# The gate spreading matmuls of a two-layer PEER trunk in the rounded float format, with three one-hot rows a token and another deal of the u tiles

## The chip, the cores and the metric

The kernel runs on one core of one Trainium2 chip. The metric is the device time of one execution in microseconds (us). The program is written out by hand for five engines that run side by side and meet at semaphores: PE (TensorE, matmuls), DVE (VectorE), ACT (ScalarE), POOL (GpSimd) and SP, which issues most DMAs.

## The reference, cut to what matters

The model has two layers. Each adds three sub-layers to a residual of 512 tokens by 1024: a mixer (gated DeltaNet and forgetting attention), a cross attention, and a PEER retrieval layer. The change lies in the last one alone:

```python
s1 = einsum('mhd,hnd->mhn', q[:, :, 0], sub_keys[0]); s2 = ...   # 8 heads, 128 keys a side
v1, i1 = top_k(s1, 16); v2, i2 = top_k(s2, 16)
cand_s = v1[..., :, None] + v2[..., None, :]                      # 256 candidates a head
top_s, top_pos = top_k(cand_s, 16)                                # 128 picks a token in all
idx = take_along_axis(i1 * 128 + i2, top_pos); gate = softmax(top_s)
act = gelu(einsum('mhkd,md->mhk', expert_u[idx], x))
y   = einsum('mhk,mhkd->md', act * gate, expert_v[idx])
```

There are 16384 experts, numbered by a high key and a low key of 128 values each.

## The kernel before, in words

Tokens stand in four blocks of 128 (t = 0 to 3). The experts are not gathered for three of the four blocks: the activations of all 16384 experts are computed, and the gates are laid out as a dense table in which all but the picked experts are zero. Block 0 is done by gathering, with DMAs, in the last stage.

**Stage S_PICK** is the one the change touches. Two kinds of work run in it side by side.

The first kind is the expert activations: 128 **u tiles** a layer, one for each high key. For tile n, SP loads `u_raw`, ACT copies it to the rounded format (`split_u`, L1079), POOL subtracts to get the low part (L1655), and PE runs `expert_acts`: 8 chunks of three matmuls of 128x128 weights by 512 columns, all in the rounded format (L447, L448, L449: high by high, high by low, low by high; the rounded format keeps fewer bits of a float, so a full value takes two parts). ACT applies gelu (L1083) and stores the result by a DMA. Two slots are used in turn, in PSUM too.

The second kind is the choice of experts, a chain on DVE. For each block t, DVE runs the **pick**: 16 top-16 searches over 128 keys (from L1458 on), 8 over 256 candidates, then it turns the positions into high and low keys (L1491 to L1497). ACT takes the exponential of the gates (L1131; L1115 for block 0), DVE normalises them (L1501 to L1512) and signals `picks_ready`. PE transposes the three rows (high key, low key, gate) of the 128 tokens (L795), ACT copies them to `pickT` (L1134), and then comes the **spread** of the block: 32 steps of four tokens. For each token, DVE writes two rows of 128 values as one-hot vectors over `iota`: one with the gate at the high key (L1522, is_equal and mult) and one with a 1 at the low key (L1523, is_equal). PE multiplies them, 128x128 weights by 128 columns in full float32 (L808), which gives the table of that token's gates, and ACT copies the four tables to `gstage` (L1146). `hot` is a ring of four sets of such rows, so DVE can be four steps ahead of PE; PSUM has two banks for the tables. Block 0 has a pick but no spread.

The order of PE's work is dealt out by hand: `U_FIRST` = 20 u tiles at the start; then for each of the blocks 1 to 3 `U_PICK` = 20 u tiles, with the wait for `picks_ready` and the transposes before the last of them, and `U_SPREAD` = 16 u tiles, each followed by two steps of the spread. ACT and DVE have loops of the same shape. ACT issues the exponential for a block when it is through with the u tiles before the last two of U_PICK. ACT also stores the table of the block before (`gates_store`) in four DMAs at the start of a U_PICK stretch.

After S_PICK comes S_PEER, which multiplies activations and gates and runs the second product; nothing in it is changed.

Of the kernel before, what the change touches and what calls it, by code (L numbers as in the profile page):

```python
# [19 lines left out]
P = 128  # L20
# [3 lines left out]
NT = SEQ // P  # L24
# [17 lines left out]
HOT = 4  # L42
HOTS = P // HOT
GATE_CHUNKS = 4
U_SPREAD = 16
U_PICK = 20
U_FIRST = NEXP_HI - (NT - 1) * (U_PICK + U_SPREAD)
NG = NT - 1
GATHERS = 4
N_SLOTS = P  # L50
HOTS_PER_U = HOTS // U_SPREAD
QUAD = 4
PAIR = 2 * QUAD

# [49 lines left out]
def trunk_kernel(nc, x, mem, weights, params, consts, keys, expert_u, expert_v, out):  # L104
    f32, u32 = mybir.dt.float32, mybir.dt.uint32
    ALU, ACT, AX = mybir.AluOpType, mybir.ActivationFunctionType, mybir.AxisListType
# [6 lines left out]
    with ctx:  # L113
# [19 lines left out]
        PS = ctx.enter_context(nc.psum_tensor("PS", [P, 8, 512], f32))  # L133
# [7 lines left out]
        iota = cst[:, CC["iota"]:CC["iota"] + P]  # L141
# [19 lines left out]
        def area(name, offset, *dims, dt=f32):  # L161

            n = int(np.prod(dims))
            assert offset + n <= ARENA, (name, offset, dims)
            return nc.alloc_sbuf_tensor_at(name, [P, *dims], dt, offset=base + 4 * offset)[:]

        def area_r(name, offset, *dims):
            return area(name, offset, *dims, dt=f32r)
# [78 lines left out]
        keys_sb = area("keys_sb", 16384, 16, P)  # L247
        scores = area("scores", 18432, NT, 16 * P)

        hot_own = area("hot", 8192, 2, 2, HOT * P)  # L250

        def hot(t, s):
            return hot_own[:, s] if s < 2 else scores[:, t, (s - 2) * 2 * HOT * P:(s - 1) * 2 * HOT * P].rearrange("p (k n) -> p k n", k=2)

        u_raw = area("u_raw", 10240, 2, DC * P)
        u_hi, u_lo = area_r("u_hi", 12288, 2, DC * P), area_r("u_lo", 14336, 2, DC * P)
        act_ring = area("act_ring", 16384, 2, SEQ)
# [23 lines left out]
        pickT = sb("pickT", [P, 3, P])  # L281
# [15 lines left out]
        def lsem(name):  # L297
# [27 lines left out]
        gate_diff, gate_exp, picks_ready, pickT_done, pickT_stored = (lsem("gate_diff"), lsem("gate_exp"), lsem("picks_ready"),  # L325
                                                                      lsem("pickT_done"), lsem("pickT_stored"))
        x_hi_ready, x_lo_ready = lsem("x_hi_ready"), lsem("x_lo_ready")
        w_hi_ready, w_lo_ready, w_used = lsem("w_hi_ready"), lsem("w_lo_ready"), lsem("w_used")
        hot_ready, spread_done, spread_stored = lsem("hot_ready"), lsem("spread_done"), lsem("spread_stored")
# [22 lines left out]
        def stage_end(eng, l, k):  # L352
            eng.drain().then_inc(stage_done, 1)
            eng.wait_ge(stage_done, 4 * (k + 1))
# [76 lines left out]
        def _(pe):  # L431
            mm = nc.tensor.matmul
# [70 lines left out]
            with nc.tensor.Fori(0, DEPTH) as l:  # L503
# [24 lines left out]
                for t in range(NT):  # L528
# [7 lines left out]
                    for e in range(t + 1):  # L536
                        lf_e = lf[:, e * FH:(e + 1) * FH]
                        last = mm(PS[0:FH, 4, t * P:(t + 1) * P], lf_e, tri if e == t else ones, start=e == 0, stop=e == t)
# [46 lines left out]
                for k in range(4, 4 * LEVELS):  # L585
                    t = k % 4
# [186 lines left out]
                def expert_acts(n, slot):  # L773
                    pe.wait_ge(uhi_ready, n + 3)
                    pe.wait_ge(ulo_ready, n + 3)
                    pe.wait_ge(gelu_done, n + 1)
                    for c in range(DC):
                        cs = slice(c * P, (c + 1) * P)
                        last = parts_product(PS[:, slot, :], u_hi[:, slot, cs], u_lo[:, slot, cs], h_hi[:, c, :], h_lo[:, c, :],
                                             c == 0, c == DC - 1)  # L780
                    last.then_inc(act_done, 1)
# [5 lines left out]
                for t in range(NG):  # L787
                    u0 = U_FIRST + t * (U_PICK + U_SPREAD)
                    with nc.tensor.Fori(0, U_PICK // 2 - 1) as j:
                        for slot in range(2):  # L790
                            expert_acts(j * 2 + (u0 + slot), slot)
                    expert_acts(u0 + U_PICK - 2, 0)
                    pe.wait_ge(picks_ready, t + 1)
                    for k in range(3):
                        last = nc.tensor.transpose(PS[:, 4, k * P:(k + 1) * P], picked[:, k, :], ident)  # L795
                    last.then_inc(pickT_done, 1)
                    expert_acts(u0 + U_PICK - 1, 1)
                    with nc.tensor.Fori(0, U_SPREAD // 2) as j:
                        for slot in range(2):
                            expert_acts(j * 2 + (u0 + U_PICK + slot), slot)  # L800
                            for m in range(HOTS_PER_U):
                                ring = slot * HOTS_PER_U + m
                                step = j * (2 * HOTS_PER_U) + (t * HOTS + ring)
                                pe.wait_ge(hot_ready, step + 1)
                                pe.wait_ge(spread_stored, step + 1)
                                for e in range(HOT):
                                    es = slice(e * P, (e + 1) * P)
                                    last = mm(PS[:, 5 + ring % 2, es], hot(t + 1, ring % 4)[:, 1, es], hot(t + 1, ring % 4)[:, 0, es], start=True, stop=True)  # L808
                                last.then_inc(spread_done, 1)
                stage_end(pe, l, S_PICK)  # L810

                def expert_values(g, k, first, final):
# [27 lines left out]
        def _(act):  # L840
# [40 lines left out]
            with nc.scalar.Fori(0, DEPTH) as l:  # L881
# [210 lines left out]
                def acts_step(j, slot, first=False, final=False):  # L1092
                    if not final:
                        split_u(j * 2 + (slot + 2), j + 1, slot)
                    gelu_saved(j * 2 + slot, j, slot, first)
# [23 lines left out]
                for t in range(NG):  # L1119
                    j0 = (U_FIRST + t * (U_PICK + U_SPREAD)) // 2  # L1120
                    pairs = U_PICK // 2
                    if t:
                        with nc.scalar.Fori(0, GATE_CHUNKS) as j:
                            gates_store(t - 1, j)
                            for slot in range(2):
                                acts_step(j + j0, slot)
                    with nc.scalar.Fori(GATE_CHUNKS if t else 0, pairs - 1) as j:
                        for slot in range(2):
                            acts_step(j + j0, slot)
                    act.wait_ge(gate_diff, t + 2)  # L1130
                    fn(picked[:, 2, :], picked[:, 2, :], ACT.Exp).then_inc(gate_exp, 1)  # L1131
                    acts_step(pairs - 1 + j0, 0)
                    act.wait_ge(pickT_done, t + 1)
                    fn(pickT[:, 0:3, :].rearrange("p k n -> p (k n)"), PS[:, 4, 0:3 * P], ACT.Copy).then_inc(pickT_stored, 1)  # L1134
                    acts_step(pairs - 1 + j0, 1)
                    if t:
                        act.wait_ge(gates_out, 16 * GATE_CHUNKS * t)

                    def spread_pair(j, final=False):
                        for slot in range(2):  # L1140
                            acts_step(j + (j0 + pairs), slot, final=final)
                            for m in range(HOTS_PER_U):
                                ring = slot * HOTS_PER_U + m
                                step = j * (2 * HOTS_PER_U) + ring
                                act.wait_ge(spread_done, step + (t * HOTS + 5))
                                fn(gstage[:, :, bass.ds(step * HOT, HOT)],  # L1146
                                   PS[:, 5 + ring % 2, :].rearrange("p (e i) -> p i e", i=P), ACT.Copy).then_inc(spread_stored, 1)

                    last_pair = t == NG - 1
                    with nc.scalar.Fori(0, U_SPREAD // 2 - last_pair) as j:  # L1150
                        spread_pair(j)
                    if last_pair:
                        spread_pair(U_SPREAD // 2 - 1, final=True)
                    act.wait_ge(spread_stored, 2 + (t + 1) * HOTS)
                stage_end(act, l, S_PICK)
                with nc.scalar.Fori(0, NEXP_HI // PAIR) as g:
# [18 lines left out]
        def _(dve):  # L1175
# [52 lines left out]
            with nc.vector.Fori(0, DEPTH) as l:  # L1228
# [238 lines left out]
                for t in range(NT):  # L1467
# [45 lines left out]
                    dve.drain().then_inc(picks_ready, 1)  # L1513
                    dve.wait_ge(pickT_stored, t)

                    with v.Fori(0, HOTS // 4) as j:
                        for k in range(4):
                            dve.wait_ge(spread_done, j * 4 + ((t - 1) * HOTS + k + 1))
                            for e in range(HOT):
                                es = slice(e * P, (e + 1) * P)  # L1520
                                hi_key, lo_key, gate_col = (pickT[:, r, bass.ds(j * (4 * HOT) + k * HOT + e, 1)] for r in range(3))
                                v.tensor_scalar(hot(t, k)[:, 0, es], iota, hi_key, gate_col, ALU.is_equal, ALU.mult)  # L1522
                                last = v.tensor_scalar(hot(t, k)[:, 1, es], iota, lo_key, None, ALU.is_equal)  # L1523
                            last.then_inc(hot_ready, 1)
                stage_end(dve, l, S_PICK)
                v.tensor_copy(place_f[:], row_index[:])
# [217 lines left out]
```

## Time and profile before

| | us |
|---|---|
| median of 3 runs | 4652.38 |
| lowest, highest | 4649.85, 4658.05 |
| the profiled execution | 4654.71 |
| span of its instructions | 4652.9 |
| PE busy | 4295.0 (92%) |
| PE weight loads busy | 3504.9 (75%) |
| DVE busy | 2697.0 (58%) |
| POOL busy | 1963.6 (42%) |
| ACT busy | 1528.6 (33%) |
| mean granted TensorE clock | 0.924 of 2.4 GHz |

The busy time of a matmul is modelled and overlaps its neighbours', so the distance between starts is what a matmul costs. Weight loads (PEld) overlap matmuls. S_PICK runs from 993.6 us to about 1779 us in the first layer and again some 2321 us later in the second.

### The profile page before, as it was taken

To read this page: it belongs to the slowest core of one execution; us is meant where nothing else is said; L and a number is where in the kernel's file an instruction comes from. 1 tells how busy PE (TensorE), PEld (TensorE's weight loads), DVE (VectorE), ACT (ScalarE), POOL (GpSimd) and SP (SyncE) were. 2 spreads that over 40 slices of the span, in tenths; PEclk is the share of its full clock that TensorE was granted. 3 is DMA by queue.
4 is the path that set the end of the run, shared out by engine and by line. 5 is a ranking of instruction groups with operands and counts; after the bars stand their busy time and mean duration, and the time that the engine had idled before them with its cause. 6 is when DMAs were issued, how large, how long until landed. Compare 5 with 4: busy or idle time off the path is not lost.

```text
span 4652.9 us, 65532 instructions
## 1 busy us (share of the span) xinstructions
PE 4295.0 (92%) x20162; PEld 3504.9 (75%) x20162; DVE 2697.0 (58%) x5793; ACT 1528.6 (33%) x2418; POOL 1963.6 (42%) x1210
## 2 busy tenths in 40 slices
PE   6879888899999998999978798888999999999998
PEld 5738666688888887888756386666888888878887
DVE  4143622237586867888741436232475868678887
ACT  3311434333333333333333114343333333333332
POOL 3322033434343435777433210333343434367774
PEclk9967688999999999999988676889999999999999
DMA  3200011224353537999622000112243535379996
GB/s 117 90 0 1 28 73 73 84 73 145 126 198 125 201 122 268 343 339 333 253 92 90 0 1 28 73 73 91 73 145 124 201 122 202 120 285 343 337 341 244
DMA packets 218275, 695.15 MB, mean 149 GB/s; under 512 B 28032, under 2 KB 60800, under 8 KB 209936
## 3 DMA queue, kind: packets, MB, share of 16 engines
q1 hardware_dynamic: 132320, 448.83, 27.6%
q0 software_dynamic: 45888, 138.58, 7.8%
q10 hardware_dynamic: 39920, 105.92, 6.1%
q8 instruction: 76, 1.25, 0.1%
q14 instruction: 71, 0.58, 0.0%
HBM read 590.44 MB, written 102.79 MB: 149 GB/s over the span
## 4 chain that ended last, share of the span: by engine, by line
PE 63%; issue 23%; POOL 7%; DVE 3%; ACT 2%; DVEq 1%; ACTq 1%; POOLq 1%; DMA 0%
PE PS L447 16%; PE PS L448 16%; PE PS L449 16%; POOL u_lo L1655 6%; PE PS L499 2%; PE PS L808 1%; PE PS L489 1%; PE PS L629 1%; PE PS L628 1%; PE PS L593 1%; PE PS L579 1%; PE PS L723 1%; PE PS L623 1%; PE PS L618 1%; PE PS L656 1%
## 5 line engine op out<-in xcount | busy, mean ns | idle before, releaser
L1655 POOL TENSOR_TENSOR u_lo<-u_raw,u_hi 128x1024 fp32r<-128x1024 f32 x256 | 624.4, 2439 | 970.7 <-ACT u_hi L1079 970.7
L447 PE MATMUL PS<-h_hi,u_hi 128*128 128x512 f32 x2048 | 806.0, 394 | 2.4 <-POOL u_lo L1655 1.3
L448 PE MATMUL PS<-h_lo,u_hi 128*128 128x512 f32 x2048 | 797.3, 389 | 0.0
L449 PE MATMUL PS<-h_hi,u_lo 128*128 128x512 f32 x2048 | 797.2, 389 | 0.0
L1592 POOL TENSOR_TENSOR w_lo<-wring,w_hi 128x512 fp32r<-128x512 f32 (+1 forms) x352 | 459.2, 1309 | 619.9 <-ACT w_hi L864 616.9
L447 PE MATMUL PS<-v_hi,g_hi 128*128 128x512 f32 x1536 | 602.6, 392 | 22.8 <-DVE g_lo L1549 22.8
L448 PE MATMUL PS<-v_lo,g_hi 128*128 128x512 f32 x1536 | 601.6, 392 | 0.0
L449 PE MATMUL PS<-v_hi,g_lo 128*128 128x512 f32 x1536 | 601.2, 391 | 0.0
L1079 ACT ACTIVATE u_hi<-u_raw 128x1024 fp32r<-128x1024 f32 x256 | 271.1, 1060 | 949.1 <-PE PS L449 891.9
L1160 ACT ACTIVATE v_hi<-v_raw 128x1024 fp32r<-128x1024 f32 x256 | 271.6, 1061 | 568.6 <-PE PS L449 560.2
L1673 POOL DMA_INDIRECT v_row<-in_expert_v,row_index x256 | 382.6, 1495 | 167.6 <-DVE X L1559 110.0
L447 PEld LDWEIGHTS PS<-h_hi,u_hi 128*128 128x128 f32 x2048 | 384.8, 188 | 80.6 <-issue 4.0
L449 PEld LDWEIGHTS PS<-h_hi,u_lo 128*128 128x128 f32 x2048 | 384.4, 188 | 80.2
L448 PEld LDWEIGHTS PS<-h_lo,u_hi 128*128 128x128 f32 x2048 | 384.8, 188 | 76.2
L1667 POOL DMA_INDIRECT act<-acts_dram,act_index x256 | 392.4, 1533 | 108.0 <-issue 77.4
L864 ACT ACTIVATE w_hi<-wring 128x512 fp32r<-128x512 f32 (+1 forms) x352 | 215.2, 611 | 544.3 <-PE PS L449 476.7
L1559 DVE SCALAR_TENSOR_TENSOR X<-v_row,w,X 128x1024 f32<-128x1024 f32 x256 | 328.9, 1285 | 65.0 <-issue 44.9
L447 PEld LDWEIGHTS PS<-v_hi,g_hi 128*128 128x128 f32 x1536 | 290.9, 189 | 85.4 <-ACT v_hi L1160 15.3
L1553 DVE TENSOR_TENSOR v_lo<-v_raw,v_hi 128x1024 fp32r<-128x1024 f32 x256 | 313.4, 1224 | 71.5 <-ACT v_hi L1160 71.5
L449 PEld LDWEIGHTS PS<-v_hi,g_lo 128*128 128x128 f32 x1536 | 290.8, 189 | 61.0
L448 PEld LDWEIGHTS PS<-v_lo,g_hi 128*128 128x128 f32 x1536 | 290.9, 189 | 60.4
L1522 DVE TENSOR_SCALAR hot<-cst,pickT 128x128 f32<-128x128 f32 x384 | 222.0, 578 | 77.4 <-PE PS L808 47.4
(299 smaller groups left out, 7233.6 us busy)
## 6 DMA issues: line engine op xcount, KB each, us to landing
u_raw<-in_expert_u SPq DMA_DIRECT2D x256, 512.0 KB, 3.5
v_raw<-in_expert_v SPq DMA_DIRECT2D x256, 512.0 KB, 7.8
wring<-in_weights SPq DMA_DIRECT2D x44, 2048.0 KB, 7.8
acts_dram<-act_ring ACTq DMA_DIRECT2D x256, 256.0 KB, 2.1
saved<-acts_dram SPq DMA_DIRECT2D x64, 768.0 KB, 11.6
gates_dram<-gstage ACTq DMA_DIRECT2D x16, 2048.0 KB, 7.5
gates<-gates_dram SPq DMA_DIRECT2D x64, 512.0 KB, 6.2
crow_all<-crow_dram ACTq DMA_DIRECT2D x2, 2048.0 KB, 8.0
```

The costliest lines, as they stand in the source:

```text
L447: mm(bank_ap, a_hi, b_hi, start=first, stop=False)
L448: mm(bank_ap, a_hi, b_lo, start=False, stop=False)
L449: return mm(bank_ap, a_lo, b_hi, start=False, stop=final)
L1079: fn(u_hi[:, slot, :], u_raw[:, slot, :], ACT.Copy).then_inc(uhi_ready, 1)
L1160: fn(v_hi[:, k % QUAD, :], v_raw[:, k % QUAD, :], ACT.Copy).then_inc(vhi_ready, 1)
L1522: v.tensor_scalar(hot(t, k)[:, 0, es], iota, hi_key, gate_col, ALU.is_equal, ALU.mult)
L1553: v.tensor_tensor(v_lo[:, k % QUAD, :], v_raw[:, k % QUAD, :], v_hi[:, k % QUAD, :].bitcast(f32), ALU.subtract).then_inc(vlo_ready, 1)
L1559: v.scalar_tensor_tensor(X[:, 0, :], v_rows[r][:], w0[:, bass.ds(g * PAIR + k, 1)], X[:, 0, :], ALU.mult, ALU.add).then_inc(macs_done, 1)
L1592: g.tensor_tensor(w_lo[:, c % WCHUNKS, 0:cols], wring[:, s, c, 0:cols], w_hi[:, c % WCHUNKS, 0:cols].bitcast(f32), ALU.subtract).then_inc( ...
L1655: g.tensor_tensor(u_lo[:, slot, :], u_raw[:, slot, :], u_hi[:, slot, :].bitcast(f32), ALU.subtract).then_inc(ulo_ready, 1)
L1667: g.indirect_dma_start(act0[:, k:k + 1], None, acts_by_place, bass.IndirectOffsetOnAxis(act_index[:, k:k + 1], 0)).then_inc(act_gathered[h ...
L1673: g.indirect_dma_start(v_rows[k % GATHERS][:], None, value_rows, bass.IndirectOffsetOnAxis(row_index[:, k:k + 1], 0)).then_inc(row_gathere ...
```

## The change

- The one-hot rows are written in the rounded format (`area_r`), and the matmuls of L808 thereby run in it. A one-hot row is exact in it, a gate is not, so the gate is split in two parts: ACT writes the rounded gate to `gate_hi`, DVE subtracts it from the gate in `pickT` once a block, and a token now has **three rows**: the high part at the high key, the low part at the high key, and the 1 at the low key. DVE makes three instructions a token in place of two.
- PE runs two matmuls a token in the rounded format (both parts by the same one-hot weights, added up in PSUM) in place of one in full float32.
- The ring of `hot` has two sets in place of four, so DVE can be two steps ahead.
- The u tiles are dealt out anew: U_SPREAD 24 (was 16), U_PICK 14 (was 20), so U_FIRST is 14 (was 20). The spread runs in rounds of six u tiles with eight steps, which come 1, 1, 2, 1, 1, 2 behind the tiles.

```diff
-U_SPREAD = 16
-U_PICK = 20
+U_SPREAD = 24
+U_PICK = 14
+U_ROUND = 6
+STEPS_AFTER = (1, 1, 2, 1, 1, 2)
+STEPS_ROUND = sum(STEPS_AFTER)
 U_FIRST = NEXP_HI - (NT - 1) * (U_PICK + U_SPREAD)
...
-        hot_own = area("hot", 8192, 2, 2, HOT * P)
+        hot_own = area_r("hot", 8192, 3, HOT * P)
+        hot_by_block = [area_r(f"hot{t}", 18432 + t * 16 * P, 3, HOT * P) for t in range(NT)]
...
+            return hot_by_block[t] if s else hot_own
+
+        gate_hi = area_r("gate_hi", 18304, P)
...
-                    with nc.tensor.Fori(0, U_SPREAD // 2) as j:
-                        for slot in range(2):
-                            expert_acts(j * 2 + (u0 + U_PICK + slot), slot)
-                            for m in range(HOTS_PER_U):
...
+                    with nc.tensor.Fori(0, U_SPREAD // U_ROUND) as j:
+                        ring = 0
+                        for i in range(U_ROUND):
+                            expert_acts(j * U_ROUND + (u0 + U_PICK + i), i % 2)
+                            for _ in range(STEPS_AFTER[i]):
+                                step = j * STEPS_ROUND + (t * HOTS + ring)
+                                rows = hot(t + 1, ring % 2)
                                 pe.wait_ge(hot_ready, step + 1)
                                 pe.wait_ge(spread_stored, step + 1)
                                 for e in range(HOT):
                                     es = slice(e * P, (e + 1) * P)
-                                    last = mm(PS[:, 5 + ring % 2, es], hot(t + 1, ring % 4)[:, 1, es], hot(t + 1, ring % 4)[:, 0, es], start=True, stop=True)
+                                    mm(PS[:, 5 + ring % 2, es], rows[:, 2, es], rows[:, 0, es], start=True, stop=False)
+                                    last = mm(PS[:, 5 + ring % 2, es], rows[:, 2, es], rows[:, 1, es], start=False, stop=True)
                                 last.then_inc(spread_done, 1)
...
-                    fn(pickT[:, 0:3, :].rearrange("p k n -> p (k n)"), PS[:, 4, 0:3 * P], ACT.Copy).then_inc(pickT_stored, 1)
+                    fn(gate_hi[:], PS[:, 4, 2 * P:3 * P], ACT.Copy)
+                    fn(pickT[:, 0:3, :].rearrange("p k n -> p (k n)"), PS[:, 4, 0:3 * P], ACT.Copy)
+                    act.drain().then_inc(pickT_stored, 1)
...
+                    v.tensor_tensor(pickT[:, 2, :], pickT[:, 2, :], gate_hi.bitcast(f32), ALU.subtract)
+                    dve.drain()
                     with v.Fori(0, HOTS // 4) as j:
                         for k in range(4):
-                            dve.wait_ge(spread_done, j * 4 + ((t - 1) * HOTS + k + 1))
+                            dve.wait_ge(spread_done, j * 4 + ((t - 1) * HOTS + k + 3))
+                            rows = hot(t, k % 2)
                             for e in range(HOT):
...
+                                v.tensor_scalar(rows[:, 0, es], iota, pickT[:, 0, at], gate_hi[:, at].bitcast(f32), ALU.is_equal, ALU.mult)
+                                v.tensor_scalar(rows[:, 1, es], iota, pickT[:, 0, at], pickT[:, 2, at], ALU.is_equal, ALU.mult)
+                                last = v.tensor_scalar(rows[:, 2, es], iota, pickT[:, 1, at], None, ALU.is_equal)
                             last.then_inc(hot_ready, 1)
```

The loop of ACT is rewritten to the same rounds (`spread_round` in place of `spread_pair`), with the same work a step.

## Rows read from the trace of the kernel before

**Rows 1.** Busy time in two stretches of S_PICK: PE, PEld, DVE, ACT, POOL; then clock, DMA.

```profile
993.00:1140.00 147.00, 146.45 (x647) 121.23 (x647) 109.14 (x399) 46.41 (x57) 63.01 (x26) 1.00 0.40 136
1206.00:1328.00 122.00, 122.00 (x671) 105.79 (x670) 100.56 (x302) 45.96 (x68) 41.64 (x18) 1.00 0.34 113
```

**Rows 2.** Groups of PE by shape in 993 to 1780 us, with idle time before them.

```profile
L447 PE MATMUL PS<-h_hi,u_hi 128*128 128x512 f32 x1024 | 403.0, 394 | 1.3 <-POOL u_lo L1655 0.8 <-issue 0.6
L808 PE MATMUL PS<-hot 128*128 128x128 f32 x384 | 46.7, 275 | 0.0
```

**Rows 3.** Timeline of POOL: two u tiles in a row without spread steps.

```profile
1196.35 2.39 POOL L1655 TENSOR_TENSOR u_lo<-u_raw,u_hi 128x1024 fp32r<-128x1024 f32 x1 [3.05 <-ACT u_hi L1079]
1201.79 2.39 POOL L1655 TENSOR_TENSOR u_lo<-u_raw,u_hi 128x1024 fp32r<-128x1024 f32 x1 [3.05 <-ACT u_hi L1079]
```

**Rows 4.** Timeline: one u tile and its two steps in the spread.

```profile
1228.31 0.34 DVE L1522 TENSOR_SCALAR scores<-cst,pickT 128x128 f32<-128x128 f32 x1
1228.56 0.28 DVE L1523 TENSOR_SCALAR scores<-cst,pickT 128x128 f32<-128x128 f32 x1
1228.76 0.34 DVE L1522 TENSOR_SCALAR scores<-cst,pickT 128x128 f32<-128x128 f32 x1
...
1231.39 0.39 PE L449 MATMUL PS<-h_hi,u_lo 128*128 128x512 f32 x1
1232.87 2.56 DVE L1522 TENSOR_SCALAR hot<-cst,pickT 128x128 f32<-128x128 f32 x1 [1.31 <-PE PS L808]
...
1238.63 0.39 PE L449 MATMUL PS<-h_hi,u_lo 128*128 128x512 f32 x1
```

**Rows 5.** Timeline of DVE: where the four picks begin (L1458) and go on (L1501).

```profile
995.04 0.29 DVE L1458 MAX8 top<-scores 128x8 f32<-128x128 f32 x1 [102.16 <-ACTq L353]
...
1095.70 0.29 DVE L1501 TENSOR_REDUCE rsum<-picked 128x8 f32<-128x128 f32 x1 [23.38 <-ACT picked L1115]
...
1097.32 0.29 DVE L1458 MAX8 top<-scores 128x8 f32<-128x128 f32 x1
...
1204.50 0.29 DVE L1501 TENSOR_REDUCE rsum<-picked 128x8 f32<-128x128 f32 x1 [33.74 <-ACT picked L1131]
...
1318.35 0.28 DVE L1458 MAX8 top<-scores 128x8 f32<-128x128 f32 x1
...
1430.15 0.29 DVE L1501 TENSOR_REDUCE rsum<-picked 128x8 f32<-128x128 f32 x1 [29.86 <-ACT picked L1131]
...
1543.99 0.28 DVE L1458 MAX8 top<-scores 128x8 f32<-128x128 f32 x1
...
1655.90 0.29 DVE L1501 TENSOR_REDUCE rsum<-picked 128x8 f32<-128x128 f32 x1 [28.84 <-ACT picked L1131]
```

**Rows 6.** Timeline of PE: rounded matmuls of 16 columns, then of 256 columns.

```profile
205.44 0.26 PE L447 MATMUL PS<-w_hi,x_hi 128*128 128x16 f32 x1
...
209.46 0.26 PE L447 MATMUL PS<-w_hi,x_hi 128*128 128x16 f32 x1
...
696.80 0.28 PE L447 MATMUL PS<-mem_hi,w_hi 128*128 128x256 f32 x1
...
699.28 0.28 PE L447 MATMUL PS<-mem_hi,w_hi 128*128 128x256 f32 x1
```

**Rows 7.** Groups of DVE over the span: 1024 values at two rates.

```profile
L1553 DVE TENSOR_TENSOR v_lo<-v_raw,v_hi 128x1024 fp32r<-128x1024 f32 x256 | 313.4, 1224 | 71.5 <-ACT v_hi L1160 71.5
L1192 DVE TENSOR_SCALAR hn<-X,stats 128x1024 f32<-128x1024 f32 x24 | 17.4, 748 | 91.5 <-ACTq L353 69.1 <-ACT stats L852 22.4
```

**Rows 8.** Timeline: from the transposes of block 1 to its first one-hot row.

```profile
1205.90 0.49 PE L795 MATMUL PS<-cst,picked 128*128 128x128 f32 x3
...
1210.43 0.35 DVE L1522 TENSOR_SCALAR hot<-cst,pickT 128x128 f32<-128x128 f32 x1 [5.00 <-ACT pickT L1134]
```

**Rows 9.** Timeline and a window of PE behind a gap (columns as in rows 1).

```profile
1783.61 0.76 PE L447 MATMUL PS<-v_hi,g_hi 128*128 128x512 f32 x1 [4.53 <-DVE g_lo L1549]
...
1786.00:1788.00 2.00, 2.00 (x9) 1.58 (x8) 0.00 (x0) 0.00 (x0) 1.69 (x2) 0.79 0.48 173
```

More of the change, by code:

```diff
@@ L50 @@
 N_SLOTS = P
-HOTS_PER_U = HOTS // U_SPREAD
 QUAD = 4
@@ L248, in trunk_kernel @@
         scores = area("scores", 18432, NT, 16 * P)
-        hot_own = area("hot", 8192, 2, 2, HOT * P)
+        hot_own = area_r("hot", 8192, 3, HOT * P)
+        hot_by_block = [area_r(f"hot{t}", 18432 + t * 16 * P, 3, HOT * P) for t in range(NT)]
         def hot(t, s):
-            return hot_own[:, s] if s < 2 else scores[:, t, (s - 2) * 2 * HOT * P:(s - 1) * 2 * HOT * P].rearrange("p (k n) -> p k n", k=2)
+            return hot_by_block[t] if s else hot_own
+        gate_hi = area_r("gate_hi", 18304, P)
         u_raw = area("u_raw", 10240, 2, DC * P)
@@ L797, in _ @@
                     expert_acts(u0 + U_PICK - 1, 1)
-                    with nc.tensor.Fori(0, U_SPREAD // 2) as j:
-                        for slot in range(2):
-                            expert_acts(j * 2 + (u0 + U_PICK + slot), slot)
-                            for m in range(HOTS_PER_U):
-                                ring = slot * HOTS_PER_U + m
-                                step = j * (2 * HOTS_PER_U) + (t * HOTS + ring)
+                    with nc.tensor.Fori(0, U_SPREAD // U_ROUND) as j:
[5 more added lines that the diff above has]
+                                rows = hot(t + 1, ring % 2)
                                 pe.wait_ge(hot_ready, step + 1)
@@ L807, in _ @@
                                     es = slice(e * P, (e + 1) * P)
-                                    last = mm(PS[:, 5 + ring % 2, es], hot(t + 1, ring % 4)[:, 1, es], hot(t + 1, ring % 4)[:, 0, es], start=True, stop=True)
+                                    mm(PS[:, 5 + ring % 2, es], rows[:, 2, es], rows[:, 0, es], start=True, stop=False)
+                                    last = mm(PS[:, 5 + ring % 2, es], rows[:, 2, es], rows[:, 1, es], start=False, stop=True)
                                 last.then_inc(spread_done, 1)
+                                ring += 1
                 stage_end(pe, l, S_PICK)
@@ L1137, in _, with spread_round @@
                         act.wait_ge(gates_out, 16 * GATE_CHUNKS * t)
[L1139 to L1144, printed above, removed]
+                    def spread_round(j, final=False):
+                        ring = 0
+                        for i in range(U_ROUND):
+                            acts_step(j * (U_ROUND // 2) + (j0 + pairs + i // 2), i % 2, final=final and i >= U_ROUND - 2)
+                            for _ in range(STEPS_AFTER[i]):
+                                step = j * STEPS_ROUND + ring
                                 act.wait_ge(spread_done, step + (t * HOTS + 5))
@@ L1147, in spread_pair @@
                                    PS[:, 5 + ring % 2, :].rearrange("p (e i) -> p i e", i=P), ACT.Copy).then_inc(spread_stored, 1)
[L1149 to L1153, printed above, removed]
+                                ring += 1
+                    rounds = U_SPREAD // U_ROUND
+                    last_block = t == NG - 1
+                    with nc.scalar.Fori(0, rounds - last_block) as j:
+                        spread_round(j)
+                    if last_block:
+                        spread_round(rounds - 1, final=True)
                     act.wait_ge(spread_stored, 2 + (t + 1) * HOTS)
@@ L1514, in _ @@
                     dve.wait_ge(pickT_stored, t)
+                    v.tensor_tensor(pickT[:, 2, :], pickT[:, 2, :], gate_hi.bitcast(f32), ALU.subtract)
+                    dve.drain()
                     with v.Fori(0, HOTS // 4) as j:
                         for k in range(4):
-                            dve.wait_ge(spread_done, j * 4 + ((t - 1) * HOTS + k + 1))
+                            dve.wait_ge(spread_done, j * 4 + ((t - 1) * HOTS + k + 3))
+                            rows = hot(t, k % 2)
                             for e in range(HOT):
[L1520 to L1523, printed above, removed]
+                                es, at = slice(e * P, (e + 1) * P), bass.ds(j * (4 * HOT) + k * HOT + e, 1)
+                                v.tensor_scalar(rows[:, 0, es], iota, pickT[:, 0, at], gate_hi[:, at].bitcast(f32), ALU.is_equal, ALU.mult)
+                                v.tensor_scalar(rows[:, 1, es], iota, pickT[:, 0, at], pickT[:, 2, at], ALU.is_equal, ALU.mult)
+                                last = v.tensor_scalar(rows[:, 2, es], iota, pickT[:, 1, at], None, ALU.is_equal)
                             last.then_inc(hot_ready, 1)
```

## The prediction, made before the changed kernel was run

> **What bounds the kernel now.** I read the busy time by stretch first: in S_PICK PE is busy all of the time at full clock, in the stretch of u tiles and picks as well as in the spread, while DVE is busy 109 of 147 us and 101 of 122 us [rows 1]. PE's groups say the same: 1.3 us idle before the 1024 L447 matmuls of the u tiles in a layer, and none before the instructions of L808 [rows 2]. So this stage, some 785 us of each layer, is bound by PE, and PE's time in it is made of two prices. A u tile (24 matmuls) costs 5.44 us: that is the distance between two of POOL's subtractions when no spread step lies between [rows 3]. A u tile with two steps costs 1238.63 - 1231.39 = 7.24 us [rows 4], so a step costs (7.24 - 5.44) / 2 = 0.90 us. Each of its four float32 matmuls appears as two instructions (96 steps a layer, two groups of 384, of which rows 2 show one), so an instruction costs 0.90 / 8 = 0.1125 us. All 192 steps together are 173 us.
>
> Then I read how close DVE's chain comes behind. It is late nowhere now: at the end of a pick DVE stands idle for 23.38 us (block 0) and 33.74, 29.86 and 28.84 us (blocks 1 to 3), until ACT's exponential comes [rows 5]. A pick lasts from its first L1458 to the beginning of that idle time (the start of L1501 less the idle time in its bracket): 1072.3 - 995.0 = 77.3, 1170.8 - 1097.3 = 73.4, 1400.3 - 1318.4 = 81.9 and 1627.1 - 1544.0 = 83.1 us; mean 78.9 [rows 5]. They differ because POOL's subtraction of 2.39 us [rows 3] can hold up a DVE instruction: L1522 took 2.56 us beside it and 0.34 us otherwise [rows 4], 2.2 us more.
>
> **PE's part: the price of a step.** Removed: eight instructions of 0.1125 us. Added: eight rounded matmuls of 128 columns (two a token), each with its own load of 128x128 weights; that the two of a token share their weights saves no load, as L447 and L448 share theirs and each has its own. No row has this shape. From below: with 16 columns a rounded matmul still costs (209.46 - 205.44) / 36 = 0.112 us, which the weight load must set. From above: with 256 columns it costs (699.28 - 696.80) / 21 = 0.118 us [rows 6]. A step then costs 0.89 to 0.94 us; I take 0.112 us a matmul, as 128 columns lie well under the 256 that barely show above the floor: a gain of 0.4 us a layer (bounds: 0.4 gained, 96 x 0.044 = 4.2 lost).
>
> The Trainium skill ("TensorE: Matmul & The Clock Gate", Back-to-back issue gap) gives about 81 ns a matmul for a sustained stream of weight loads and matmuls at 128 columns. By that page the steps would give back 192 x 8 x (0.1125 - 0.081) = 48 us, an estimate. The row of 16 columns, taken at full clock, disagrees with it for this format.
>
> **DVE's part in the spread.** From start to start L1522 costs 0.25 us and L1523 0.20 us [rows 4], so four tokens cost 1.8 us now and 4 x (0.25 + 0.25 + 0.20) = 2.8 us after, plus 2.2 us for one blocked turn a u tile. What writing the rounded format costs here no row shows. From below nothing; from above the slower rate, (1224 - 748) x 128 / 1024 = 60 ns an instruction [rows 7]. I take nothing, since L1553 shows no more for writing it than its rate. Per three u tiles and four steps PE needs 3 x 5.44 + 4 x 0.90 = 19.9 us, DVE 4 x 2.8 + 3 x 2.2 = 17.8 us. With two sets of rows the tightest place is the second of two steps in a row: its rows may be begun 5.44 + 0.90 = 6.3 us before they are wanted, and take 2.8 + 2.2 = 5.0 us. It fits, with 1.3 us to spare; I cost it at nothing. The copy of `gate_hi` (about 0.3 us on ACT), its drain and DVE's subtraction (0.3 us) come before the first rows, which now start 4.5 us behind the transposes [rows 8]; PE wants them after two u tiles, 10.9 us behind. Even 5.3 us and a blocked step of 5.0 us are in time. If that cover were gone the three blocks would pay 0.8 us each. ACT has as many copies in the spread as before, POOL and SP keep their work, and ACT's table stores start with the U_PICK stretch, which still gives them 14 tiles (76 us).
>
> **The new deal of the tiles: where PE runs dry.** PE waits for `picks_ready` before the last tile of U_PICK.
>
> First block. PE gets there after 14 + 13 = 27 tiles: 993.6 + 27 x 5.44 = 1140.5 us (now: 39 tiles, 1205.8; the transposes stand at 1205.90 [rows 8]). DVE begins at 995.0 as now. Pick 0 ends at 1072.3 and finds the exponential done (ACT comes to it after 12 tiles, about 1062), so pick 1 begins 23.4 us earlier than now, at 1073.9, and at 78.9 us ends at 1152.8. Its tail, L1501 to L1512 and the drain, adds 1.0 us: 1153.8. PE waits **13.3 us** (7.8 with the shortest pick, 17.5 with the longest).
>
> Blocks 2 and 3. Let E be the end of PE's spread. DVE's last rows can only be begun when the third step from the end is through, 5.44 + 2 x 0.90 = 7.2 us before E, and take 5.0 us, so the next pick begins at E - 2.2 (now, with four sets, it begins while two u tiles with their steps are still to come). It ends, with its tail, at E - 2.2 + 78.9 + 1.0 = E + 77.7. PE is there after 13 tiles, E + 70.7. It waits **7.0 us** (1.5 to 11.2), each time.
>
> While PE waits, the feed of u tiles stops and POOL with it, so the end of the pick runs free of a blocked turn (2.2 us) about every second time: 1 us off each wait. And the clock falls: behind a gap of 4.53 us the first matmul takes 0.76 us, and the mean clock of 1786 to 1788 is 0.79 [rows 9]; from 1783.6 to 1786.8, some 3.2 us, PE runs at 1.2 instead of 2.4 GHz and loses 1.6 us. That is paid three times a layer.
>
> Sum of a layer: 13.3 + 7.0 + 7.0 - 3.0 + 3 x 1.6 - 0.4 = 28.7 us; two layers 57.4. All of it is on PE's path, so it is added in full: 4652.4 + 57.4, about **4710 us**. The profiled execution, 4654.7 us with a span of 4652.9, stands 2.3 us over the median; from it the same sum gives 4712. With the shortest pick everywhere, no clock loss in the two short gaps and matmuls of 0.112 us: 7.8 + 1.5 + 1.5 - 3 + 1.6 - 0.4 = 9 a layer, 4670. With the longest, 0.118 us and nothing off: 17.5 + 22.4 + 4.8 + 4.2 = 49, 4750.
>
> **Rivals.**
> (A) The weight load is hidden in part. Midway between 0.112 and the 0.064 of (B) is 0.088 us; 192 x 8 x 0.0245 = 38 us come back and the waits stay: 4672, and with the shortest picks 4635. Half of it counts as no change.
> (B) Faster: the cost follows the columns. From 512 (5.44 / 24 = 0.227 us) and 256 (0.118) a straight line leads to 0.064 us at 128; 192 steps gain 75 us, more than the 57 of the waits: 4635. DVE would then be nearly level with PE (17.8 of 18.4 us). It decides from about 0.07 us a matmul downward. For both: the floor is read from one stretch of 48 matmuls. Against: that stretch is even.
> (C) A rounded matmul of 128 columns is no faster than the float32 one of that shape, 0.225 us. A step is 1.8 us, 192 steps lose 173 us: 4883. Neither 16 nor 256 columns look like it.
> (D) DVE becomes the bound of the spread: with 60 ns more an instruction and the blocked turns kept, four steps take 4 x 3.5 + 6.6 = 20.6 us against PE's 19.9; 0.7 us are lost 48 times, 34 us on top: 4744, or 4784 with the longest picks.
>
> **How the numbers follow.** About 0.2% (9 us) is what a measurement of this kernel can tell from no change. Forecast 0.63, A 0.12, B 0.12, C 0.06, D 0.07. Faster is B: 0.12. Same is half of A: 0.06. Slower is the rest: 0.82. The range 4660 to 4765 takes in the forecast with its bounds, the middle of A and of D, and leaves out B and C (0.18).
>
> **What would show it.** In the profile after: idle time of PE before L795 of about 12 us in the first block and 6 us in the other two, in each layer, ended by DVE's L1512, with the clock at 0.50 just behind; DVE's idle time before L1501 gone; the matmuls of the spread 0.112 us apart; no wait of PE for `hot`; L1522's line still blocked once a u tile. The prediction is wrong if a step takes clearly under 0.85 us, if PE waits for one-hot rows in the spread, or if pick 1 is through before the 27th tile.

## The result, and the profile after

The changed kernel takes 4710.91 us (median of 4 runs, 4698.01 to 4719.68) beside 4652.41 us for the kernel before (4 runs, 4649.85 to 4658.05): a ratio of 1.0125, with a 95% interval of 1.0104 to 1.0145. It is slower, by 58.5 us. The forecast was 4710, slower. The profiled execution took 4714.98 us, 60.3 more than the one of before.

First the list of PE's waits of the changed kernel: what was waited for, us in total, times, longest.

```profile
PE PS L451 <- POOL w_lo L1606: 38.4, 10, 4.4
PE PS L799 <- DVEq L1524: 38.1, 6, 9.0
...
PE PS L451 <- ACT u_hi L1086: 2.4, 2, 1.3
PE PS L451 <- POOL u_lo L1669: 1.9, 3, 0.9
```

The first line was there before. The second is new: L799 are the transposes of the picks (L795 before), and the releaser is the drain at the end of DVE's pick. PE had no such wait before. There is no line in the whole list in which PE waits for `hot`. The last two are short stops of the feed of u tiles; before they came to 1.3 us. The timeline of PE shows where the three waits of the first layer lie, the first with the u matmul behind it:

```profile
1150.65 0.90 PE L799 MATMUL PS<-cst,picked 128*128 128x128 f32 x3 [8.98 <-DVEq L1524]
1151.20 0.78 PE L451 MATMUL PS<-h_hi,u_hi 128*128 128x512 f32 x1
...
1395.99 0.90 PE L799 MATMUL PS<-cst,picked 128*128 128x128 f32 x3 [3.81 <-DVEq L1524]
...
1646.03 0.90 PE L799 MATMUL PS<-cst,picked 128*128 128x128 f32 x3 [8.72 <-DVEq L1524]
```

In the second layer the same three waits are 8.97, 3.81 and 3.81 us. Behind each wait PE is slow, as the windows show (length, PE busy, granted clock, DMA share, GB/s):

```profile
1150.00:1152.00 2.00, 1.35 (x5) 0.50 0.04 8
...
1154.00:1156.00 2.00, 2.00 (x6) 0.50 0.00 0
1156.00:1158.00 2.00, 2.00 (x9) 0.92 0.00 0
...
1392.00:1394.00 2.00, 0.18 (x1) 1.00 0.59 229
1394.00:1396.00 2.00, 0.01 (x1) 0.81 0.00 0
1396.00:1398.00 2.00, 2.00 (x7) 0.50 0.80 240
...
1400.00:1402.00 2.00, 2.00 (x6) 0.50 0.01 4
1402.00:1404.00 2.00, 2.00 (x10) 0.98 0.00 0
```

A granted clock of 0.50 is 1.2 GHz. A gap of 3.81 us brings it down as a gap of 8.98 us does, and PE then works up to 6 us at half speed (some 2.7 us at the least, behind the wait at 3744.28): the u matmuls are 0.43 us apart where they are otherwise 0.227, and the transposes are slower too. From the first transpose to the start of the last matmul of the u tile behind it PE takes 5.57 us in the kernel before, where it doesn't wait. Behind the six gaps it takes 8.27, 8.47, 8.05, 8.26, 6.89 and 7.23 us. That is 1.3 to 2.9 us too much each time, 13.8 us in all.

The spread. In the timeline of POOL the distance between two subtractions is again what a u tile costs with the steps behind it:

```profile
1299.14 2.45 POOL L1669 TENSOR_TENSOR u_lo<-u_raw,u_hi 128x1024 fp32r<-128x1024 f32 x1 [3.94 <-ACT u_hi L1086]
1306.43 2.54 POOL L1669 TENSOR_TENSOR u_lo<-u_raw,u_hi 128x1024 fp32r<-128x1024 f32 x1 [4.84 <-ACT u_hi L1086]
1312.83 2.45 POOL L1669 TENSOR_TENSOR u_lo<-u_raw,u_hi 128x1024 fp32r<-128x1024 f32 x1 [3.86 <-ACT u_hi L1086]
```

A tile with two steps takes 7.29 us, one with a single step 6.40; before, the tile with two took 7.24 [rows 4]. Inside a step the timeline of PE shows an even 0.112 us a matmul, from the second one on:

```profile
1311.49 0.22 PE L813 MATMUL PS<-hot 128*128 128x128 f32 x1
1311.55 0.28 PE L814 MATMUL PS<-hot 128*128 128x128 f32 x1
1311.66 0.27 PE L813 MATMUL PS<-hot 128*128 128x128 f32 x1
...
1312.22 0.28 PE L814 MATMUL PS<-hot 128*128 128x128 f32 x1
1312.33 0.45 PE L451 MATMUL PS<-h_hi,u_hi 128*128 128x512 f32 x1
1312.62 0.40 PE L452 MATMUL PS<-h_lo,u_hi 128*128 128x512 f32 x1
```

DVE writes three rows a token, and one of them is still held up by POOL's subtraction (here the 2.43 us beside the subtraction that begins at 1312.83, as L1522 was in [rows 4]):

```profile
1310.39 0.34 DVE L1535 TENSOR_SCALAR hot<-cst,pickT,gate_hi 128x128 fp32r<-128x128 f32 x1
1310.65 0.34 DVE L1536 TENSOR_SCALAR hot<-cst,pickT 128x128 fp32r<-128x128 f32 x1
...
1311.10 0.34 DVE L1535 TENSOR_SCALAR hot<-cst,pickT,gate_hi 128x128 fp32r<-128x128 f32 x1
...
1312.67 0.35 DVE L1535 TENSOR_SCALAR hot<-cst,pickT,gate_hi 128x128 fp32r<-128x128 f32 x1 [0.78 <-PE PS L814]
1312.93 2.43 DVE L1536 TENSOR_SCALAR hot<-cst,pickT 128x128 fp32r<-128x128 f32 x1
1315.28 0.28 DVE L1537 TENSOR_SCALAR hot<-cst,pickT 128x128 fp32r<-128x128 f32 x1
```

Busy time by stretch (columns as in [rows 1]):

```profile
993.00:1140.00 147.00, 146.45 (x651) 121.29 (x650) 130.05 (x446) 47.93 (x59) 63.49 (x26) 1.00 0.39 136
...
1206.00:1328.00 122.00, 122.00 (x629) 103.67 (x628) 109.17 (x316) 41.98 (x61) 46.05 (x19) 1.00 0.37 130
```

In the first stretch DVE is busy 130 of 147 us where it was 109: its 23 us of waiting for ACT's exponential are gone. Its slack in the pick is used up, and PE runs dry at 1141.7 us, 9 us ahead of DVE.

The stage itself can be measured in the timelines of PE, from the first u matmul of a layer to the start of its last spread matmul. Before it is 785.2 and 784.7 us in the two layers, after it is 820.2 and 813.7: 64.0 us more. All the rest of the profiled execution is 3.6 us shorter, though no part of it was changed.

### The profile page after: what moved, and what is told of

It is laid out like the page before. It is cut to its first block, busy times and chain, and to the rows that moved or that the text cites. A ratio compares the mean times of both kernels' runs of the same rounds, so it can differ in the third digit from the quotient of the medians.

```text
span 4713.3 us, 66720 instructions
## 1 busy us (share of the span) xinstructions
PE 4311.9 (91%) x20162; PEld 3510.3 (74%) x20162; DVE 2980.8 (63%) x6567; ACT 1534.1 (33%) x2424; POOL 1969.0 (42%) x1210
## 4 chain that ended last, share of the span: by engine, by line
PE 76%; DVE 13%; issue 4%; DVEq 3%; ACT 2%; POOL 1%; ACTq 1%; POOLq 0%; DMA 0%
PE PS L451 20%; PE PS L453 19%; PE PS L452 19%; PE PS L814 2%; PE PS L503 2%; DVE scores L1505 2%; PE PS L813 2%; DVEq L1486 1%; DVE rest L1471 1%; PE PS L493 1%; DVE topi L1476 1%; DVE scores L1502 1%; PE PS L632 1%; PE PS L633 1%; DVE top L1474 1%
## 5 line engine op out<-in xcount | busy, mean ns | idle before, releaser
L1536 DVE TENSOR_SCALAR hot<-cst,pickT 128x128 fp32r<-128x128 f32 x768 | 455.2, 593 | 0.0
L1535 DVE TENSOR_SCALAR hot<-cst,pickT,gate_hi 128x128 fp32r<-128x128 f32 x768 | 259.3, 338 | 140.6 <-PE PS L814 138.3
```

The costliest lines, as they stand in the source:

```text
L1536: v.tensor_scalar(rows[:, 1, es], iota, pickT[:, 0, at], pickT[:, 2, at], ALU.is_equal, ALU.mult)
```

## The experiments

The state before the runs: the theory is that the loss comes from the new deal of the tiles, which asks for the picks too early for DVE, and that the new format is nearly free for PE. The rivals are that the three rows with two sets cost something by themselves, and that the rounded matmuls do. The first four kernels ran beside a kernel before of 4646.89 us (13 runs), the other three beside 4650.42 us (19 runs).

**The change with the old deal of the tiles.** Format, rows, sets and split of the gate as after.

```diff
-U_SPREAD = 24
-U_PICK = 14
-U_ROUND = 6
-STEPS_AFTER = (1, 1, 2, 1, 1, 2)
+U_SPREAD = 16
+U_PICK = 20
+U_ROUND = 4
+STEPS_AFTER = (2, 2, 2, 2)
```

> The changed kernel with the old deal of the u tiles (U_FIRST 20, U_PICK 20, U_SPREAD 16, two steps behind every tile): format, three rows and two sets alone. Theory 1 (the new deal makes PE wait for the picks, the format itself costs PE little but needs DVE time): the waits before the transposes go away, but a tile with two steps now asks DVE for 2 x 2.84 + 2.2 = 7.9 us where PE needs 7.3, so DVE bounds the spread and 96 tiles lose 0.6 us each: 4652 + 58 + 4 = about 4710 us (4690 to 4720), with PE waiting for one-hot rows in most tiles. Rival (the format is free and the new deal alone costs the 58 us): 4652 to 4662, no wait for rows.

Measured: 4930.32 us (4922.53 to 4941.76), ratio 1.0603 (1.0580 to 1.0627), 283 us above the kernel before and 219 above the changed one. The time is 210 us above the top of the expected range. DVE's 7.9 us for two steps were right (below), but the price of the overrun was far off. The first line of PE's waits says what it is:

```profile
PE PS L813 <- DVE hot L1537: 137.6, 48, 3.0
```

PE waits 2.9 us for one-hot rows in every second of the 96 tiles of the spread. The timeline of DVE, POOL and PE at one of them:

```profile
1269.31 2.45 POOL L1669 TENSOR_TENSOR u_lo<-u_raw,u_hi 128x1024 fp32r<-128x1024 f32 x1 [10.68 <-ACT u_hi L1086]
...
1269.41 2.44 DVE L1536 TENSOR_SCALAR hot<-cst,pickT 128x128 fp32r<-128x128 f32 x1
...
1276.60 2.49 POOL L1669 TENSOR_TENSOR u_lo<-u_raw,u_hi 128x1024 fp32r<-128x1024 f32 x1 [4.84 <-ACT u_hi L1086]
1276.73 2.44 DVE L1537 TENSOR_SCALAR hot<-cst,pickT 128x128 fp32r<-128x128 f32 x1
...
1279.23 0.47 PE L813 MATMUL PS<-hot 128*128 128x128 f32 x1 [2.96 <-DVE hot L1537]
```

The rows of two steps are 8 tokens at 0.71 us (L1535 to L1535), 5.7 us, and 2.2 for the held-up instruction: 7.9 us, while a tile with two steps takes 7.3. DVE is 0.6 us short a tile. It does not show as 0.6 us: the last of the 24 instructions (at 1276.73) would have been through at 1276.9, but the next tile's subtraction begins at 1276.60 and holds it for 2.44 us. The gap of 2.96 us then brings the clock down:

```profile
1276.00:1278.00 2.00, 0.27 (x3) 1.00 0.00 0
1278.00:1280.00 2.00, 0.77 (x4) 0.58 0.35 131
1280.00:1282.00 2.00, 2.00 (x9) 0.50 0.81 252
...
1284.00:1286.00 2.00, 2.00 (x8) 0.71 0.00 0
```

In POOL's timeline a tile lasts 7.3 and 13.2 us in turn. The long one is 5.9 us too long, of which 2.96 are the wait and the other 3 the half clock, and 48 x 5.9 = 283 us is the size of the whole loss. So the new deal isn't the mistake it seemed: it makes the three rows fit, with single steps between the double ones.

**The new deal alone.** The kernel before (float32 rows, two a token, four sets) with the deal and the rounds of after.

```diff
-U_SPREAD = 16
-U_PICK = 20
+U_SPREAD = 24
+U_PICK = 14
+U_ROUND = 6
+STEPS_AFTER = (1, 1, 2, 1, 1, 2)
...
-                                    last = mm(PS[:, 5 + ring % 2, es], hot(t + 1, ring % 4)[:, 1, es], hot(t + 1, ring % 4)[:, 0, es], start=True, stop=True)
+                                    last = mm(PS[:, 5 + ring % 2, es], rows[:, 1, es], rows[:, 0, es], start=True, stop=True)
```

> The kernel before (float32 matmuls, two rows a token, four sets) with the new deal of the u tiles and the rounds of six tiles with eight steps. Theory 1: with four sets DVE is through some 16 us before PE ends a spread, so the picks of blocks 2 and 3 are in time, and only the first block waits, about 9 us and 2.8 us of half clock behind it, twice: 4652 + 24 = about 4676 us (4665 to 4690). Rival (the deal alone costs it all, whatever the ring): 4700 to 4715 with six waits of 4 to 9 us.

Measured: 4672.99 us (4667.52 to 4676.88), ratio 1.0045 (1.0028 to 1.0062), as expected. PE's waits have one line for the picks:

```profile
PE PS L797 <- DVEq L1519: 18.0, 2, 9.0
```

That is the first block of each layer; in the other two the wait is gone, because with two rows and four sets DVE runs further ahead of PE: it begins the next pick at 1303.73, 14.6 us before the end of PE's spread, where after it is 2.0 us. So of the 38 us of waits the deal alone makes 18, and the three rows in two sets the other 20. The experiment with two sets alone, below, bears on which of the two it is. POOL's timeline gives the price of the float32 steps in the same rounds:

```profile
1238.18 2.39 POOL L1661 TENSOR_TENSOR u_lo<-u_raw,u_hi 128x1024 fp32r<-128x1024 f32 x1 [3.95 <-ACT u_hi L1083]
1245.42 2.40 POOL L1661 TENSOR_TENSOR u_lo<-u_raw,u_hi 128x1024 fp32r<-128x1024 f32 x1 [4.85 <-ACT u_hi L1083]
1251.77 2.40 POOL L1661 TENSOR_TENSOR u_lo<-u_raw,u_hi 128x1024 fp32r<-128x1024 f32 x1 [3.95 <-ACT u_hi L1083]
```

7.24 us with two steps and 6.35 with one; after, 7.29 and 6.40. The rounded matmuls cost 0.05 us more in each tile that is followed by steps, one or two alike. The experiments below with one part and with the third row taken out show the same 0.05 us with two rows a token, so it doesn't come from the third row.

**A deal between the two.** The changed kernel with 22 tiles in the spread and 16 in the pick.

```diff
-U_SPREAD = 24
-U_PICK = 14
-U_ROUND = 6
-STEPS_AFTER = (1, 1, 2, 1, 1, 2)
+U_SPREAD = 22
+U_PICK = 16
+U_ROUND = 22
+STEPS_AFTER = (1, 2) * 10 + (1, 1)
```

> The changed kernel with a third deal: U_SPREAD 22, U_PICK 16, U_FIRST 14, the 32 steps behind the tiles as 1, 2, 1, 2, ..., 1, 1. Two more tiles cover each pick (10.9 us). Theory 1: waits before the transposes vanish or stay under 2 us, DVE needs 12.9 us for two tiles and three steps against PE's 13.7, so no wait for rows either; what is left is the dearer step, 0.93 against 0.90 us: 4652 + 7 = about 4660 us (4655 to 4672). Rival (the format costs the time, wherever the tiles lie): 4695 or more.

Measured: 4656.83 us (10 runs, 4646.49 to 4670.89), ratio 1.0024 (1.0010 to 1.0038). PE waits nowhere for picks or for `hot`. With six steps in four tiles DVE still keeps up, and the two tiles more in the pick cover the wait. That is 10 us above the kernel before that ran beside it, where after is 58.5 us above its own: some 49 us of the loss are given back. For 7 of the 10 us the rounded steps would answer (132 tiles with steps at 0.05 us).

**One part of the gate.** The kernel before with its one-hot rows in the rounded format and one matmul a token in it. The gate is rounded and its low part is left out.

```diff
-        hot_own = area("hot", 8192, 2, 2, HOT * P)
+        hot_own = area_r("hot", 8192, 2, 2, HOT * P)
+        hot_by_block = [area_r(f"hot{t}", 18432 + t * 16 * P, 2, 2, HOT * P) for t in range(NT)]
...
-            return hot_own[:, s] if s < 2 else scores[:, t, (s - 2) * 2 * HOT * P:(s - 1) * 2 * HOT * P].rearrange("p (k n) -> p k n", k=2)
+            return hot_own[:, s] if s < 2 else hot_by_block[t][:, s - 2]
```

> The kernel before with its one-hot rows and the gate simply rounded: two rows a token, four sets, one rounded matmul a token in place of one float32 matmul, old deal. The low part of the gate is left out. Theory (a matmul of this size costs 0.112 us for its weight load, however many passes it makes): two steps cost 8 x 0.112 + 0.07 = 0.97 us in place of 1.80, a tile with two steps 6.4 us, DVE needs 5.8: 96 x 0.83 = 80 us gained, about 4572 us (4560 to 4590). Rival (rounded matmuls of 128 columns cost as much as the float32 ones, so that the price is not the instruction's): 4650.

Measured: 4574.68 us (4571.57 to 4578.44), ratio 0.9833 (0.9816 to 0.9849), as expected and the fastest of all. POOL's timeline:

```profile
1229.09 2.41 POOL L1656 TENSOR_TENSOR u_lo<-u_raw,u_hi 128x1024 fp32r<-128x1024 f32 x1 [3.88 <-ACT u_hi L1080]
1235.48 2.44 POOL L1656 TENSOR_TENSOR u_lo<-u_raw,u_hi 128x1024 fp32r<-128x1024 f32 x1 [3.98 <-ACT u_hi L1080]
```

A tile with two steps of four matmuls is 6.39 us, just what a tile with one step of eight is after. So it is the count of rounded matmuls that is paid, at 0.112 us each: one in place of a float32 pair halves the step, two give nothing.

**Two sets alone.** The kernel before with two sets of rows in place of four.

```diff
-                            dve.wait_ge(spread_done, j * 4 + ((t - 1) * HOTS + k + 1))
+                            dve.wait_ge(spread_done, j * 4 + ((t - 1) * HOTS + k + 3))
```

(and `k % 2`, `ring % 2` in the rows used)

> The kernel before with two sets of one-hot rows in place of four, all else as before (float32, two rows, old deal). Theory 1 (it is DVE's third row together with two sets that starves PE, not two sets by themselves): DVE needs 3.6 + 2.2 = 5.8 us for the two steps of a tile that PE takes 7.24 us for, the rows are in time, 4645 to 4655 us and no wait for rows. Rival (a ring of two is too short whatever DVE's work): waits of about 3 us in every second tile, 4750 or more.

Measured: 4649.19 us (10 runs, 4642.97 to 4660.14), ratio 0.9999 (0.9987 to 1.0010): nothing. In the old deal the pick has 20 tiles of cover, so a later begin of the pick costs nothing, and two rows a token fit between the steps with two sets. But the pick does begin later. In the timelines of DVE and PE it begins 1.9 us before the end of PE's spread (1324.07), where it was 9.1 us in the kernel before and is 2.0 us in the changed one. So two sets alone bring the pick to nearly the place that it has after, without the third row. That they would then cost the same 20 us in the new deal is likely, but was not run.

**The third row taken out.** The first experiment, with the low row not written; the second matmul of a token reads the high row again, so the gate counts twice and its low part is left out. PE's work is the same.

```diff
-                                    last = mm(PS[:, 5 + ring % 2, es], rows[:, 2, es], rows[:, 1, es], start=False, stop=True)
+                                    last = mm(PS[:, 5 + ring % 2, es], rows[:, 2, es], rows[:, 0, es], start=False, stop=True)
...
-                                v.tensor_scalar(rows[:, 1, es], iota, pickT[:, 0, at], pickT[:, 2, at], ALU.is_equal, ALU.mult)
```

> The run e1_old_deal (rounded format, two sets, old deal) with the low part's row not written by DVE; PE still makes both matmuls of a token, the second one with the high part again, so that the output is not the reference's. Theory 1: DVE's work for two steps falls from 7.9 to 5.8 us, the 48 waits and the half clock behind them go away, and the tile with two steps keeps 7.29 us: 4650 to 4660 us, some 275 us less than with the third row. Rival (the rounded matmuls or the writing of the rounded format starve PE): over 4800 us.

Measured: 4657.74 us (10 runs, 4647.75 to 4666.52), ratio 1.0012 (1.0001 to 1.0023), 272.6 us less than the first experiment. The third instruction a token is what DVE lacks time for in the old deal. Two sets and the rounded matmuls together cost only 7 us there, 5 of which are the 0.05 us in each of 96 tiles (7.29 us with two steps, here too).

**The gap filled.** The changed kernel with 16 float32 matmuls of the identity, 32 instructions on PE, into an unused PSUM bank ahead of the wait for the picks.

```diff
+                    for _ in range(16):
+                        mm(PS[:, 7, 0:P], ident, ident, start=True, stop=True)
                     pe.wait_ge(picks_ready, t + 1)
```

> The changed kernel with 16 float32 matmuls of 128 columns on constants (16 x 0.225 = 3.6 us) into a free bank, ahead of PE's wait for the picks. They change nothing of the output. Theory 1 (each gap costs its own length and then about 2 to 2.8 us at half clock): the gaps of 3.8 us are filled, the clock stays up behind them, and two to three microseconds are saved each time; the gaps of 9 us shrink to about 5.4 us and are followed by half clock as before. About 6 us less than the changed kernel, 4700 to 4710, under what its runs scatter; the granted clock behind the short gaps is what tells. Rival (the half clock does not hang on PE's idling): 0.50 behind every gap all the same.

Measured: 4704.04 us (4695.72 to 4710.23), ratio 1.0114 (1.0088 to 1.0140). The median is 7 us below that of the changed kernel, but the two kernels before that ran beside them are 2 us apart too, and the runs of the changed kernel span 4698 to 4720. So by the times alone a gain is only likely. The traces are plainer. PE's timeline at the first two waits:

```profile
1143.55 3.73 PE L798 MATMUL PS<-cst 128*128 128x128 f32 x32
1152.70 0.90 PE L801 MATMUL PS<-cst,picked 128*128 128x128 f32 x3 [5.42 <-DVEq L1526]
...
1393.96 3.73 PE L798 MATMUL PS<-cst 128*128 128x128 f32 x32
1397.94 0.55 PE L801 MATMUL PS<-cst,picked 128*128 128x128 f32 x3 [0.25 <-DVEq L1526]
```

and the clock behind them:

```profile
1150.00:1152.00 2.00, 0.00 (x0) 0.85 0.15 59
...
1154.00:1156.00 2.00, 2.00 (x7) 0.50 0.00 0
1156.00:1158.00 2.00, 2.00 (x6) 0.50 0.00 0
...
1396.00:1398.00 2.00, 1.75 (x17) 1.00 0.00 0
1398.00:1400.00 2.00, 2.00 (x11) 1.00 0.78 262
```

Where the filler covers the wait whole, in four of the six places, no matmul runs at half clock. In the first block of each layer 5.4 us stay bare behind it, and the clock falls for as long as without the filler. Measured as above, from the first transpose on, the stretch takes 5.63 to 5.66 us behind the four filled gaps (5.57 without any wait), and 8.23 and 8.46 us behind the other two. The loss goes from 13.8 to 5.9 us, so some 8 us of clock come back. The time in which PE does no work of the program goes from 38.1 to 34.2 us (filler and bare wait together). Nearly all of that is one place: the third wait of the first layer was 8.72 us and is 4.0 here, as DVE's pick, which the filler leaves as it is, took 76.9 us there in place of 81.9. So the length of that wait is not a constant of the kernel. The whole stage is 12.9 us shorter in this trace, in both layers together, while the rest of the execution is 1.2 us longer.

## Why the prediction was right, point by point

**The picks' waits: right in kind, a fifth too large.** Predicted 12.3, 6 and 6 us a layer (POOL's quiet taken off), 48.6 in all; measured 8.98, 3.81 and 8.72, then 8.97, 3.81 and 3.81: 38.1. The place of DVE's start was as said: pick 2 begins at 1317.60, 2.0 us before the end of PE's spread (2.2 predicted). What missed is the length, which was taken as a mean of 78.9 us and 1.0 for the tail. The largest part of the miss is in the first block (12.3 against 8.98, twice). Its pick takes 74.2 us:

```profile
1075.42 0.30 DVE L1469 MAX8 top<-scores 128x8 f32<-128x128 f32 x1
...
1149.63 0.29 DVE L1512 TENSOR_REDUCE rsum<-picked 128x8 f32<-128x128 f32 x1
```

That same pick was the shortest before, 73.4 us in [rows 5], and it was 73.4 us in the second layer too (3418.44 to 3491.87 in the timeline of DVE). So it had a length of its own, and the mean over the three blocks and block 0 was the wrong figure for it. With its own length the prediction had the wait at 7.8 us. In the other blocks, from 1317.60 to the transposes at 1395.99 it is 78.4 us, tail included, and from 1563.14 to 1646.03 it is 82.9. And PE was there 1.9 us later than said, at 72.6 us behind its spread in place of 70.7, 1.3 us of that a stop of the feed. In a difference between two stretches of 80 us, a few per cent of one of them are the half of it.

**The clock: right in kind, a third too small.** 3 x 1.6 us a layer, 9.6, stands against 13.8 us measured. The prediction took the 3.2 us of slow work in [rows 9] for every gap; behind four of the six gaps PE works at half speed for 5 to 6 us. That the short gaps would pay it too was the choice with least behind it, as [rows 9] show a gap of 4.5 us alone; 3.81 us and, in the first experiment, 2.96 us are enough. Filling them took it away, so it is the gap that does it.

**The price of a step: wrong in sign.** The step was priced at 8 x 0.112, a gain of 0.4 us a layer. The 0.112 is exact. But a tile followed by steps is 0.05 us longer than with float32 steps, whether one or two follow. The timelines of PE put 0.035 us of it between the first spread matmul and the first u matmul behind it (0.842 in place of 0.807 us a single step), and 0.012 in the u matmuls behind the step, which stand 0.23 to 0.24 us apart for a while. Three tiles and four steps take 20.08 us in place of 7.24 x 2 + 5.44 = 19.92; 48 such rounds with 0.15 each lose 7 us where 0.8 were to be gained. What makes the change between the two kinds of matmul dearer in the rounded format wasn't found.

**The fit of DVE in the spread: right in the result, and nearer the edge than the text made it.** PE never waits for `hot`. But the argument looked at one step at a time (5.0 us in 6.3). The count that decides is that of all rows in a stretch between equal places. In the new deal it is the prediction's own 17.8 of 19.9 us. In the old deal it is 7.9 of 7.3, and 0.6 us a tile too much cost 5.9 us in every second tile. Rival D priced an overrun of this sort at its arithmetic value, 0.7 us 48 times; had it come, it would likely have cost far more than 34 us, going by the first experiment. The expectation of the first experiment fell for the same reason.

**What was costed at nothing.** The tail of the feed: PE waits 1.26 and 0.46 us for u tiles in the first layer and 1.18, 0.55 and 0.93 in the second, 4.4 us where it was 1.3. The split of the gate is covered: the first row starts at 1152.99, 2.3 us behind the transposes.

**The sum.** 38.1 (waits) + 13.8 (clock) + 7.2 (steps) + 3.1 (feed) = 62.2 us of the 64.0 by which the stage grew; where the other 1.8 us lie is open. The rest of the execution was 3.6 us shorter, which gives the 60.3 between the profiled executions. That the total was nearly exact is luck. The waits were 10 us too large; the clock was 4, the steps 8 and the feed 3 us too small. The mechanism, PE waiting for the picks and half clock behind it, is what the forecast named.

**The rivals.** A and B, a cheaper rounded matmul, are refuted by the 0.11 us between L813 and L814 and by the experiment with one part. A rounded matmul takes 0.112 us with 16 columns and with 128, so it isn't the columns that set its pace there; that it is the weight load is argued, not shown. C is refuted by the same rows. D did not come, as writing the rounded format costs DVE next to nothing: L1535 is 0.34 us long and 0.26 from the next start, L1522 was 0.34 and 0.25.

The best of both is then the changed format without its price: one part, where a rounded gate will do, 72 us below the kernel before that ran beside it. Where both parts are wanted, the deal of 22 and 16 gives back nearly all of the loss, and the change gains nothing.

## What to carry to other kernels

Two rounded matmuls with 128 columns cost as much as one in float32, 0.112 us each beside two instructions of 0.1125, so splitting a value in two parts to leave float32 gains nothing at that shape; only what drops a matmul does. When a chain has several lengths on record, take for each place the length that it had there, not the mean: a wait is the difference of two long stretches. When tiles of cover are moved from one wait to another, compare both sides before and after: here the 23 to 34 us for which DVE had waited in each pick became 4 to 9 us of waiting on PE, and half clock behind them. A producer that another engine holds up at regular times must fit with that hold-up counted once a period over the whole period, and an overrun of 0.6 us in 7.3 cost five times its size.

## What the runs showed of the hardware that was not expected

- A gap of 2.96 us on PE was enough to bring the granted clock from 1.00 to 0.50, and it cost some 3 us more behind it. The six gaps of 3.8 to 9.0 us cost between 1.3 and 2.9 us each, and not in the order of their length (the 2.9 stand behind one of 3.81 us). Idle work of 3.73 us in four of them kept the clock at 1.00.
- A u tile with its spread steps takes 0.05 us longer with rounded 128-column matmuls than with float32 ones, though each matmul of a step is 0.112 us from the next in both.
- A DVE instruction of 128 values that meets POOL's subtraction takes 2.43 to 2.57 us whichever of the three rows it is, whether it writes the rounded format or float32 (2.56 us in [rows 4]).
